# RWKV stage of a hybrid decoder layer: block outputs with tokens on partitions, low-rank inputs projected once, and a new order of the pieces on each engine

### Which function is being tuned?

```python
def rwkv7_time_mix(p, prev, wkv0, lw):
    xm = pf + (shifted - pf) * lw['mu_shift']
    r, k, v, xw, xa, xg = split_cols(xm, [B_WIDTH] * 3 + [DECAY_LORA, AAA_LORA, GATE_LORA])
    log_w = -jax.nn.softplus(-(lw['w0'] + jnp.tanh(xw) @ lw['w2'])) - 0.5
    decay = jnp.exp(-jnp.exp(log_w))
    a = jax.nn.sigmoid(lw['a0'] + xa @ lw['a2'])
    gate = jax.nn.sigmoid(xg) @ lw['g2']
    kk = heads(k * lw['k_k'])
    kk = kk / jnp.maximum(jnp.sqrt(jnp.sum(kk * kk, axis=-1, keepdims=True)), 1e-12)
    k = k * (1.0 + (a - 1.0) * lw['k_a'])
    ...
    def step(S, inp):
        sa = jnp.einsum('bhij,bhj->bhi', S, -kk_t)
        S = (S * w_t[:, :, None, :] + sa[..., None] * (kk_t * a_t)[:, :, None, :]
             + v_t[..., None] * k_t[:, :, None, :])
        return S, jnp.einsum('bhij,bhj->bhi', S, r_t)
    ...
    yn = ((y - mean) * lax.rsqrt(var + GN_EPS)).reshape(Bn, T, B_WIDTH) * lw['gn_w'] + lw['gn_b']
    bonus = jnp.sum(rh * kh * lw['r_k'], axis=-1, keepdims=True) * vh
    out = (yn + bonus.reshape(Bn, T, B_WIDTH)) * gate
```

### Which lines change?

The functions of stage D are written anew. What each computes stays, except for the following.

- **Tokens on partitions.** `outputs` swaps its operands, so that a block's output has 128 tokens on partitions and 8 heads x 64 channels along the free axis. Mean and variance are then sums along the free axis on VectorE (`mean_y`, `centre_y`, `var_y`, ScalarE's `square_y` between them), 1/std is an add and a power on GpSimd (`root_y`), the scaling is on GpSimd (`scale_y`), and four fp32 transposes (`turn_y`) bring a unit back to channels on partitions. The products with `cen` and `bo2` for y, the product that spread 1/std, and the root on ScalarE are gone. Gain and bias of the norm are folded into the sums with bonus and gate.
- **Low-rank inputs once.** Tiles 12 to 14 are projected in units 0 to 15 only, one each at a = 0, 1 and 2. SP stores `lw`, `xg` and `xh` to `lr_scr` and loads them again for the second half of the heads.
- **Moved to GpSimd**: k2 (`key_rows`), the first sum of the inverse (`first_W`), the kept state (`kept_state`). The scaling of k by `k_k` is folded into two products (`b_rows`, `gamma_keys`). The shifted tiles have a buffer each (`tmr, tmk, tmv, tml`).
- **Order and lags.** Every piece is a function of its unit, and each engine has a list of pieces with the lag of each. The waits of a piece stand in it.
- **Start.** The second chunk of `hT` is loaded ahead of the second batch of constants, and TensorE and VectorE wait for that batch (`d_dc2`) before they begin.

TensorE's list, and the transposes of the output:

```diff
-        NU, LAG_P, LAG_C, LAG_O = 32, 4, 5, 9
+        NU = 32
...
+            pe.wait_ge(d_dc2, 96)
+            for t in range(-8, NU + 16):
+                last_tokens(t - 1)
+                turn_y(t - 10)
+                turn_v(t - 5)
+                turn_bk(t - 5)
+                step_L(t - 5, 3)
+                state(t - 6, 1)
+                step_NW(t - 5, 3)
+                low_proj(t, 2)
+                gate(t - 10)
+                norm_sum(t - 1)
+                step_L(t - 5, 4)
+                step_NW(t - 5, 4)
+                outputs_a(t - 6)
+                rhs(t - 5, 0)
+                norm_rows(t - 1)
+                outputs_b(t - 6)
+                step_L(t - 5, 5)
+                step_NW(t - 5, 5)
+                low_proj(t, 0)
+                low_proj(t, 1)
+                proj_r(t)
+                step_NW(t - 5, 6)
+                lower(t - 4)
+                proj_k(t)
+                gram_b(t - 4)
+                solve(t - 5, 0)
+                proj_v(t)
+                turn_state(t - 6)
+                step_L(t - 4, 1)
+                step_NW(t - 4, 1)
+                state(t - 5, 0)
+                decay(t)
+                gram_k(t - 4)
+                bonus(t - 9)
+                rhs(t - 5, 1)
+                rate(t)
+                step_L(t - 4, 2)
+                step_NW(t - 4, 2)
+                solve(t - 5, 1)
...
+            def turn_y(o):
...
+                pe.wait_ge(*DG.to("scl", o // 4 * 4 + 3))
+                pe.wait_ge(*DV.to("bv", o))
+                for b_ in range(4):
+                    ins = pe.transpose(pb[C2][:, b_ * 128:(b_ + 1) * 128], yt[(o // 4 * 4 + b_) % 8][:, o % 4 * 128:(o % 4 + 1) * 128], ident[:])
```

GpSimd's list, and the power:

```diff
+            for t in range(-8, NU + 16):
+                root_y(t - 8)
+                scale_y(t - 8)
+                key_rows(t - 2)
+                restore_v(t - 1)
...
+                r_rows(t - 2)
...
+                restore_k(t - 1)
+                save_v(t - 2)
+                save_r(t - 1)
+                kept_state(t - 7)
+                k_rows(t - 2)
...
+                save_k(t - 1)
+                first_W(t - 5)
+                restore_r(t)
...
+                p.tensor_tensor(out=yv[c % 2][:], in0=yv[c % 2][:], in1=pwc[:, 1:2].broadcast_to([128, 8]), op=ALU.pow).then_inc(*DG.by("pw", c))
```

VectorE's list, and the reload on SyncE:

```diff
+            for t in range(-8, NU + 16):
+                var_y(t - 7)
+                half_state(t - 6)
+                mix_v(t - 1)
+                mask_G2(t - 5)
+                bonus_v(t - 10)
+                decay_sums(t - 1)
+                evac_W(t - 5, 1)
+                norm_gain(t - 10)
+                key_scale(t - 1)
+                rate_keys(t - 1)
+                state_sum(t - 6)
+                evac_W(t - 5, 2)
+                next_state(t - 6)
+                gated(t - 10)
...
+                norm_floor(t - 1)
+                norm_inverse(t - 1)
...
+                gamma_keys(t - 1)
+                evac_W(t - 5, 3)
+                a_rows(t - 1)
+                b_rows(t - 1)
+                evac_W(t - 5, 4)
+                bonus_rows(t - 1)
...
+                mean_y(t - 6)
...
+                evac_W(t - 5, 5)
+                centre_y(t - 6)
+                mix_r(t)
+                mask_L0(t - 4)
+                mask_G1(t - 4)
+                mix_k(t)
...
+                if t % 4 == 0 and 4 <= cg < 8:
+                    s.wait_ge(*DP.to("al", t - 1))
+                    s.wait_ge(d_lwo, 64)
+                    s.dma_start(out=lw[:], in_=lr_d[cg - 4, 0:128, :]).then_inc(d_lwi, 16)
```

More of the change, by code:

```diff
@@ new lines, in restore, with restore_low @@
+            def restore(e, key, lt, dst, w_=128):
+                if e // 4 % 4:
+                    p.tensor_copy(out=dst[0:w_, 0:1], in_=carry[0:w_, lt:lt + 1]).then_inc(*DG.by(key, e))
+                else:
+                    p.memset(dst[0:w_, 0:1], 0.0).then_inc(*DG.by(key, e))
+            def restore_low(e, k):
+                if not low(e, k):
+                    return
+                if k or e:
+                    p.wait_ge(*DV.to("ml", e - 1 if k else e - 2))
+                if e >= 4:
+                    p.wait_ge(*DG.to("svl", e - 4))
+                restore(e, "rsl", 12 + k, tml, wide(12 + k))
@@ new lines, in save_low, with restore_r @@
+            def save_low(e, k):
+                if not low(e, k):
+                    return
+                w_ = wide(12 + k)
+                p.wait_ge(*DA.to("tl", e))
+                p.wait_ge(*DG.to("rsl", e))
+                p.tensor_copy(out=carry[0:w_, 12 + k:13 + k], in_=tml[0:w_, 512:513]).then_inc(*DG.by("svl", e))
+            def restore_r(e):
+                if not 0 <= e < NU:
+                    return
+                if e:
+                    p.wait_ge(*DV.to("mr", e - 1))
+                if e >= 4:
+                    p.wait_ge(*DG.to("svr", e - 4))
+                restore(e, "rsr", e % 4, tmr)
@@ L1082, in D_sync @@
             s.wait_ge(d_wkvp, 32)
+            s.wait_ge(d_lwo, 64)
+            s.wait_ge(d_xgo, 128)
         def D_tensor(pe):
@@ new lines, in norm_rows @@
+            def norm_rows(e):
+                if not 0 <= e < NU:
+                    return
+                pe.wait_ge(*DV.to("dinv", e))
+                if e >= 4:
+                    pe.wait_ge(*DA.to("BKE", e - 4))
+                else:
+                    pe.wait_ge(*DA.to("decT", e))
+                for b_ in range(4):
+                    for hp in range(2):
+                        ins = mm(pb[E1][hv(hp), b_ * 128:(b_ + 1) * 128], dinv[:, 2 * b_ + hp:2 * b_ + hp + 1].broadcast_to([128, 64]), ident[:])
+                ins.then_inc(*DP.by("D2", e))
@@ L1119, in rhs_rows, with step_L @@
-            def rhs_rows(c, j):
+            def step_L(p, k):
+                if not 0 <= p < NU:
+                    return
+                powers_ready(p, k)
+                if k == 1:
+                    pe.wait_ge(*DV.to("mL0", p))
+                    pass
+                for g in range(8):
+                    for hp in range(2):
+                        ins = mm(S2[hv(hp), g * 64:(g + 1) * 64], NW[hv(hp), g, 0, :] if k > 1 else G1[p % 2][hv(hp), g, 0, :], Lt[hv(hp), g, :])
+                ins.then_inc(*DP.by("L", p, k))
@@ new lines, in low_mix, with low_half @@
+            def low_mix(e, k):
+                if not low(e, k):
+                    return
+                cg = e // 4
+                if k == 0 and e:
+                    v.wait_ge(*DP.to("al", e - 1))
+                    v.wait_ge(d_lwo, 16 * cg)
+                if k and cg >= 3:
+                    v.wait_ge(*DP.to("gate", 4 * cg - 9))
+                    v.wait_ge(d_xgo, 32)
+                mix(e, 12 + k, E0 if k == 2 else E1, low_dst(e, k), tml, ("tl", "rsl", "ml"))
+            def low_half(e, k):
+                if not low(e, k):
+                    return
+                v.wait_ge(*DA.to("Tl", e))
+                dst = low_dst(e, k)
+                v.tensor_scalar(out=dst, in0=dst, scalar1=0.5, scalar2=0.5, op0=ALU.mult, op1=ALU.add).then_inc(*DV.by("Sl", e))
@@ new lines, in gamma_keys @@
+            def gamma_keys(e):
+                if not 0 <= e < NU:
+                    return
+                hh, _, a_, _ = unit(e)
+                v4_ = "p (b t) -> p b t"
+                v.wait_ge(*DA.to("gam", e))
+                v.wait_ge(*DV.to("mk", e))
+                if e:
+                    v.wait_ge(*DV.to("A", e - 1))
+                v.scalar_tensor_tensor(out=kk[:].rearrange(v4_, b=4), in0=kq[:].rearrange(v4_, b=4), scalar=nkk[:, 4 * hh + a_:4 * hh + a_ + 1], in1=gam[:, :, 0:128], op0=ALU.mult, op1=ALU.mult).then_inc(*DV.by("A0", e))
```

1433 lines of the change are left out of this document (890 added, 543 removed).

### What did one profiled run look like?

How to read it: one execution, slowest core, us unless ns; L and a number is a source line. 1 busy time by engine, 2 the same in 40 slices (tenths; PEclk the granted TensorE clock), 3 DMA queues, 4 the chain that set the end, 5 groups by cost and what they waited for, 6 DMA issues and landing times.

```text
span 2564.1 us, 62676 instructions; the slowest of 8 cores (2528.3 to 2564.1 us)
## 1 busy us (share of the span) xinstructions
PE 2219.4 (87%) x23979; PEld 1265.7 (49%) x23979; DVE 1337.0 (52%) x2256; ACT 1026.0 (40%) x2334; POOL 437.5 (17%) x635
## 2 busy tenths in 40 slices
PE   2899998886578888898988988868999989999998
PEld 1455454432245555555555555544544445555443
DVE  3576666876356677577766667332344422222222
ACT  5466665553234555455555454321122221111111
POOL 0343223433111112111111112000001011111000
PEclk9999999987678899899899998676999989999999
DMA  9825207311200002220000002714043235455132
GB/s 217 195 96 127 74 35 139 109 49 44 57 18 2 19 7 35 31 35 11 23 23 7 7 7 32 122 45 95 24 160 84 84 80 60 52 62 58 47 115 82
DMA packets 149379, 164.59 MB, mean 64 GB/s; under 512 B 74108, under 2 KB 119804, under 8 KB 148448
## 3 DMA queue, kind: packets, MB, share of 16 engines
q1 hardware_dynamic: 64064, 117.29, 14.2%
q0 software_dynamic: 85024, 43.29, 13.9%
HBM read 155.33 MB, written 48.52 MB: 79 GB/s over the span
## 4 chain that ended last, share of the span: by engine, by line
PE 58%; DVE 16%; issue 11%; ACT 9%; DMA 3%; POOL 2%; DVEq 1%; SPq 0%; ACTq 0%; POOLq 0%
PE ps L1086 21%; PE ps L2073 12%; PE ps L1938 7%; PE ps L2088 6%; PE ps L476 4%; DVE t_nr L749 3%; PE ps L1929 2%; ACT t_tmix L1388 2%; DVE t_G L1491 2%; POOL t_kb L706 1%; ACT t_Pq L638 1%; DMA t_Axst<-x 1%; ACT t_NW L1484 1%; DVE t_NW L1641 1%; PE ps L1713 1%
## 5 line engine op out<-in xcount | busy, mean ns | idle before, releaser
L1086 PE MATMUL ps<-t_hc,t_Wr 128*128 128x512 bf16 (+1 forms) x960 | 242.9, 402 | 37.4 <-DMA t_bo<-bo 16.1
L476 PE MATMUL ps<-t_W,t_hT 128*128 128x512 bf16 x768 | 189.5, 396 | 5.3 <-ACT t_Vr L674 2.1
L2182 DVE TENSOR_TENSOR t_actT<-t_sgl,ps 128x410 bf16<-128x410 f32 (+1 forms) x110 | 64.1, 583 | 242.5 <-PE ps L2073 242.5
L1388 ACT ACTIVATE t_tmix<-ps,t_mu_c 128x512 f32<-128x512 f32 (+1 forms) x120 | 82.5, 688 | 239.4 <-PE ps L1086 169.3
L2073 PE MATMUL ps<-t_hF,t_WU 128*128 128x410 bf16 (+1 forms) x880 | 172.2, 338 | 0.0
L2073 PE MATMUL ps<-t_hF,t_WG 128*128 128x410 bf16 (+1 forms) x880 | 171.4, 337 | 0.1
L638 ACT ACTIVATE t_Pq<-ps,t_nm 128x256 bf16<-128x256 f32 (+1 forms) x384 | 158.9, 443 | 24.7 <-DVE t_mx L757 13.7
L1086 PEld LDWEIGHTS ps<-t_hc,t_Wr 128*128 128x128 bf16 (+1 forms) x960 | 92.8, 103 | 153.7 <-issue 71.2
L1086 PE MATMUL ps<-t_NW,t_Lt 64*64 64x128 bf16 (+1 forms) x2560 | 104.9, 229 | 69.5 <-DVE t_NW L1641 27.1
L2088 PE MATMUL ps<-t_Wd,t_actT 128*128 128x512 bf16 (+1 forms) x748 | 161.8, 379 | 0.0
L2127 ACT ACTIVATE t_sgl<-ps 128x410 f32<-128x410 f32 (+1 forms) x110 | 56.5, 513 | 248.3 <-PE ps L2073 248.2
(11 more groups left out here) (361 smaller groups left out, 4594.6 us busy)
## 6 DMA issues: line engine op xcount, KB each, us to landing
t_hc<-hT_scr SPq DMA_DIRECT2D x12, 1024.0 KB, 6.6
kv_p<-t_kv SPq DMA_DIRECT2D x21, 512.0 KB, 2.9
num_scr<-t_nr SPq DMA_DIRECT2D x32, 264.0 KB, 3.0
t_nr<-num_scr SPq DMA_DIRECT2D x16, 528.0 KB, 3.9
t_Axst<-x SPq DMA_DIRECT2D x16, 512.0 KB, 11.9
t_Rx<-x SPq DMA_DIRECT2D x16, 512.0 KB, 4.3
x_scr<-t_Rx SPq DMA_DIRECT2D x16, 512.0 KB, 2.9
t_Yx<-x_scr SPq DMA_DIRECT2D x16, 512.0 KB, 4.1
```

Source lines behind the costliest of these rows:

```text
L476: ins = pe.matmul(pb[M1_ if j == 1 else M0_], lhsT=hT[:, kc, tok0:tok0 + d * 127 + 1:d], rhs=W3[k % 2][j][:, kc, :], start=(kc == 0), stop ...
L1086: return pe.matmul(out, lhsT=lhsT, rhs=rhs, start=start, stop=stop, skip_group_check=True)
L1388: a.activation(out=tmix[i % 2][0:wide(lt), 1:513], in_=pb[bk][0:wide(lt), :], func=AF.Identity, scale=mu_c[0:wide(lt), ct:ct + 1]).then_in ...
```

### What were the times without the change?

| | |
|---|---|
| three runs | median 2564.51 us (2560.59 to 2733.39) |
| the profiled execution | 2565.69 us, span of its slowest core 2564.1 |
| busy shares of the span | PE 87%, DVE 52%, ACT 40%, POOL 17% |
| norm and attention | to 640 us |
| RWKV stage (D) | 643 to 1757 us, first product at 656 |
| merge and samples | 1757 to 2084 us |
| FFN | 2084 to 2564 us |
| granted TensorE clock, mean | 0.920 on the slowest core, 0.920 to 0.939 on all |

### What happened to the run time?

Run time went down by 6.4%.

The changed kernel took **2397.66 us** (median of 4 runs, 2394.92 to 2400.57) against 2396 forecast; its ratio to the kernel before is 0.9357, 95% interval 0.9334 to 0.9379. Two of the four executions of before beside it (2560.59 and 2564.51 us) are free of the lower clock that one die sometimes shows, and times and ratios here go by such executions alone. The profiled execution took 2400.57 us, its span is 2398.6, and the slowest core is core 6.

What follows compares the result with a forecast made beforehand. No engine was full; work passed between engines in a chain of waits, TensorE carrying 58%. From 2565.7 us: loop -154, start +6, ramp -10, end -12, giving 2396; range 2330 to 2440, up to 2490 with (a).

Steps and rivals of the forecast that it cites:

- The loop: 28 passes of the RWKV stage: from 30.4 us each to 25.7 (first 12) and 24.3 (last 16), 154 us saved.
- lower bound: Loop: passes as short as VectorE's 23.2 and 22.6 us if TensorE's drains hide and its clock rises; 211 us saved.
- passes of nearly one length: Sign of a right forecast: second-half loop passes nearly equal in length, and 1.4 us shorter than the first half's.
- turn_y: TensorE's transposes waiting for GpSimd's scaled y: nothing taken; 27 us over seven passes if the power took its upper price.
- The locks: Loop: GpSimd's large products each hold one VectorE instruction 0.48 us; VectorE at 23.2 and 22.6 us, covered under TensorE.
- The start: Stage start: TensorE also waits for the second constants batch behind a 1 MB chunk; +6 us, between 0 and 9.4.
- The ramp: First four units, 84 us before: three low-rank tiles spread over three units and hidden; -10 us.
- The end: Drained passes and last outputs, 153 us before: fewer products and no separate bias step; -12 us, between 0 and -25.
- the range's lower end: Whole kernel at 2330 us: 211 us saved in the loop, the ends' -16, and 9 more for the end's bound.
- (a): Loop: large GpSimd products lock VectorE for their full length, making it the bound; 2452 us, chance 0.16.
- (b): Loop: no change, removed work was under waits that stay, three or four round trips open; 2544 us, chance 0.09.
- (c): Loop: slower, round trips of 1.5 us open at seven places in TensorE's list; 2690 us, chance 0.12.

Runs made afterwards that it cites:

- steps_adjacent: Changed kernel with squaring steps 4, 5 and 6 next to each other in TensorE's order, other pieces behind them; 2534.91 us, ratio to before 0.9891.
- low_twice: Changed kernel, but the second half projects the low-rank inputs again, without stores and reloads; ratio to before 0.9417.
- pool_to_vector: Changed kernel with k2, the first W sum and the kept state moved back from GpSimd to VectorE; 2409.68 us, ratio to before 0.9396.
- late_consts: Changed kernel, but TensorE and VectorE wait for gate weights and norm gains at first use, not ahead of the loop; ratio to before 0.9324.
- early_weights: Changed kernel, but GpSimd issues the eight loads of stage E's weights in pass 33, not behind its own tail; ratio to before 0.9355.
- vector_more: Changed kernel, but VectorE makes the bonus rows twice in each of 32 passes, 24 us of added work; ratio to before 0.9358.
- pool_narrow: Changed kernel, but GpSimd makes only 8 of 512 columns of k2 and the key rows; ratio to before 0.9349.

### Why the prediction came out, step by step

- **The loop.** Forecast -154, measured -142 on the slowest core and -152 in the mean of the cores (848.6 to 696.7). Passes of 25.7 and 24.3 us were forecast; the means are 308.8 / 12 = 25.7 and 387.9 / 16 = 24.2. The mechanism (fewer products, covered trips) is what the runs bear out: TensorE's busy and idle time fell by 80 and 74 us, steps_adjacent gives 137 us back, and low_twice 17, where the read-back had been put at 22 by products and 44 by pass marks.
- **Two terms inside it missed and cancelled.** TensorE's busy time was put at 25.1 and 23.7 us a pass and is 24.0 and 23.0; its idle time was put at 0.6 and is 1.6 and 1.2. The forecast carried the durations of the earlier trace rows over at their clock, 0.92; the clock is 0.94 to 0.96. It named a higher clock as a sign and in its lower bound, but gave it no price in the sum, and none to what a wait costs through the clock. The sign "TensorE at 0.95 of the loop" is 0.92, "VectorE at about 0.85" is 0.76, and "passes of nearly one length" holds for the means, but not for the pass with the stop.
- **The new transposes** were put at 1.0 us; at the full clock they take 0.64 to 0.66. The power over 128x8 was put at 1.7 by the straight line and measures 1.65. `turn_y` waits for GpSimd only in the last units, 5.7 us once; taking nothing for it in the loop was right.
- **The locks.** Right that they are covered, wrong in who pays: VectorE's bonus product went from a median of 1185 ns to 742, and GpSimd's products got longer, as the groups of passes at 1158 to 1256 us show beside the earlier trace rows.

```profile
L1083 POOL TENSOR_TENSOR t_kf<-t_kq,t_kf 128x512 f32<-128x512 f32 x4 | 7.2, 1792 | 17.3 <-DVE t_kf L1992 17.3
L1105 POOL TENSOR_TENSOR t_Kf<-t_kf,t_dec 128x512 bf16<-128x512 f32 x4 | 6.9, 1720 | 0.0
L1137 POOL TENSOR_TENSOR t_yv<-t_yv,t_pwc 128x8 f32<-128x8 f32 x4 | 6.6, 1646 | 0.6
...
L2157 DVE SCALAR_TENSOR_TENSOR t_yt<-t_ym,t_yt 128x512 f32<-128x512 f32 x4 | 4.2, 1056 | 0.0
...
L2002 DVE SCALAR_TENSOR_TENSOR t_rk<-t_rr,t_hrk,t_kf 128x512 bf16<-128x512 f32 x4 | 3.0, 741 | 0.0
```

  The key product on GpSimd is at 1720 where it was 1296, and GpSimd has the time: 10.4 us busy a pass (forecast 10.7). The Trainium skill, page "SBUF — State Buffer", section "Who interferes with whom", adds that the order of issue decides which of the two is blocked. The traces agree: `centre_y` takes 1056 ns where GpSimd's `t_Mst` began 0.11 us ahead of it, and 681 in pool_to_vector where `t_Kf` began 0.05 us behind it and took 1760.
- **The start**: +6.3 for +6 (+8.2 in the mean of the cores); late_consts shows that it is the wait for the second batch. **The ramp**: -7.9 for -10.
- **The end** was mis-sized: -24.7 measured, -12 taken, -25 named as the bound. The blocks 28 to 30 gave 13.5 us and the last units 8.3 in the means. The forecast took out only the products there; most of the 13.5 belongs to the next point.
- **One step was missing**, under the same heading: the loads of stage E's weights. In the kernel before GpSimd issued them from 1589 us on, ahead of the drained passes, and they moved under these (DMA share 0.57 in the earlier trace rows). GpSimd's list got root and scaling of the last block ahead of them, and the forecast asked of GpSimd's new pieces only who waits for their results, not what stands behind them in the queue: +14.0 us. The same move took the loads out from under blocks 28 to 30: early_weights puts them back there, and these passes take 73.2 us, not 63.9, of before's 77.4. So the two misses at the end are for the most part one move of the loads, and they nearly cancel.
- **The total** came within 2 us partly by luck: in the profiled executions the RWKV stage gained 155 us and not 170, and 11 more are the row of the untouched stages, which is mostly the difference between two cores.
- **A slip without weight**: the range's lower end adds 9 us for the end's bound, where from -12 to -25 it is 13.
- **Rivals.** (a) fell with vector_more, pool_narrow and pool_to_vector. (b) is what steps_adjacent nearly is (1.1% faster than before), so the chance given to it was no ornament: two wrong places in TensorE's list would have made it. (c) is not seen.

### What carries over to other kernels?

Where TensorE takes its pieces from a fixed list, ask of each product what result comes back behind it: taking a product out can cost more than it takes, if it was the cover. Price an uncovered trip at its length and, as here, up to about as much again in clock; and where TensorE idles anyway on a path that its own products lengthen, products that nobody reads can pay. When an engine's list gets new pieces, look also at what its queue held behind them, loads for the next stage above all, and move those to where few instructions are left to be disturbed.
